# Hymba layer on eight cores: output projection and MLP turned to feature-by-token, weight tiles stationary in fp32

### Which function is being tuned?

```python
def layer_output(x, fo, go, z, w_gnorm, w_o, ln2, w_up, w_down):
    ...
    mix = jnp.concatenate([fo..., go...], axis=-1)
    h = x + mix @ w_o
    u = jax.nn.relu(rmsnorm(h, ln2) @ w_up)
    return h + (u * u) @ w_down

def prompt_layer(...), sample_layer(...):      # the same weights
    ...
y_prompt = rmsnorm(yp, ln_f)
y_sample = rmsnorm(ys, ln_f)
```

### What was edited?

The output projection and the MLP compute output feature by token. The weight tiles are stationary, 128 x 128 at a time, in plain fp32, and 130 columns move: the 128 prompt tokens, the sample token and one column of zeros. The separate path of the sample token, the split into high and low parts and the transposes of the hidden activations are gone. Hidden features go in groups of three tiles: one VectorE instruction applies ReLU and the token factor to a group, one on ScalarE squares it, and the multiplications of group g by the up weights are issued ahead of those of group g - 1 by the down weights. Sums of squares over features are 8 matmuls against a matrix of ones, and the token factor is Ln followed by Exp. The ring has 29 buffers of 512 KB in place of 8; nine of the tiles are loaded in earlier stages. The output is written feature by token and turned on the host. The diff, cut to its core:

```diff
-HALF = 512
-NQ = D_FF // P
-NCH = D_FF // HALF
-PER = HALF // P
-STREAM = [("up", 0, _i) for _i in range(PER)]
-for _c in range(1, NCH):
-    STREAM += [("up", _c, _i) for _i in range(PER)] + [("dn", _c - 1, _i) for _i in range(PER)]
-STREAM += [("dn", NCH - 1, _i) for _i in range(PER)]
+NF = D_FF // P
+TRI = 3
+NG = (NF + TRI - 1) // TRI
+def members(g):
+    return list(range(TRI * g, min(TRI * (g + 1), NF)))
+STREAM = [("up", f) for f in members(0)]
+for _g in range(1, NG):
+    STREAM += [("up", f) for f in members(_g)] + [("dn", f) for f in members(_g - 1)]
+STREAM += [("dn", f) for f in members(NG - 1)]
 POS = {t: j for j, t in enumerate(STREAM)}
...
+        slot_at = [RING_A + 16384 + 4096 * i for i in range(3)] + [CK_AT + 4096 * i for i in range(4)] + [NAT_PLACE + 4096 * i for i in range(2)]
+        EARLY = len(slot_at)
+        slot_at += [ACT_AT + 4096 * i for i in range(12)] + [X_AT + 4096 * i for i in range(4)] + [XT_AT + 4096 * i for i in range(4)]
+        N_RAW = len(slot_at)
+        raw_c = [place(f"raw_c{i}", [P, D], a) for i, a in enumerate(slot_at)]
...
+            def load_mlp(j):
+                kind, f = STREAM[j]
+                if j >= N_RAW:
+                    sp.wait_ge(mlp_done, j - N_RAW + 1)
+                if kind == "up":
+                    sp.dma_start(raw_c[j % N_RAW].rearrange("p (k m) -> p k m", m=P), wup[f]).then_inc(mlp_in[j % N_RAW], 16)
+                else:
+                    sp.dma_start(raw_c[j % N_RAW][:, :], wdn[f]).then_inc(mlp_in[j % N_RAW], 16)
+            for j in range(3):
+                load_mlp(j)
             sp.wait_ge(aux_taken, taken(("ot", 0)))
...
+            sp.wait_ge(aux_taken, taken(("so", 0)))
+            sp.wait_ge(qg_ready, 1)
+            sp.dma_start(xo_t[:, :, :], xT[:, :, OWN0:TOK]).then_inc(xo_in, 16)
+            for j in range(3, 7):
+                load_mlp(j)
+            sp.wait_ge(prod_ready, 1)
+            for j in range(7, EARLY):
+                load_mlp(j)
...
-            for j in range(6):
+            for j in range(EARLY, EARLY + 6):
                 load_mlp(j)
             sp.wait_ge(s_ready, NT)
             sp.dma_start(ssm_o, ST[:, :, :]).then_inc(out_done, 16)
 
             sp.wait_ge(s_made, NT)
-            for j in range(6, len(STREAM)):
+            for j in range(EARLY + 6, len(STREAM)):
                 load_mlp(j)
...
-            for j in PARTS:
-                if j == PARTS[2]:
-                    pool.wait_ge(mix_ready, 1)
-                    pool.wait_ge(out_done, 6 * 16)
-                if MODES[j] == "P":
-                    mlp_low(pool, j)
...
+            def square_third(b, n):
+                act.wait_ge(h_ready, n)
+                act.activation(thirds(sq_t, b), thirds(h_t, b), ACT.Square).then_inc(sq2_ready, 1)
+            def token_factors(i, bank):
                 act.wait_ge(ss2_made, i + 1)
-                act.activation(st2[:, 5:6], PS[:, 7, 48 + i:49 + i], ACT.Sqrt, scale=1.0 / D, bias=eps[:, :]).then_inc(std2_ready, 1)
...
+                act.activation(rs_t[:, :], PS[:, bank, 0:NO], ACT.Ln, scale=1.0 / D, bias=eps[:, :]).then_inc(ln_done, 1)
+                act.wait_ge(ln_done, i + 1)
+                act.activation(rs_t[:, :], rs_t[:, :], ACT.Exp, scale=-0.5).then_inc(rs2_ready, 1)
+            for b in range(3):
+                square_third(b, b + 1)
+            token_factors(0, 3)
+            for g in range(NG):
+                n = len(members(g))
+                act.wait_ge(z_ready, g + 1)
+                if g >= 4:
+                    act.wait_ge(mlp_done, POS["dn", members(g - 4)[-1]] + 1)
+                act.activation(u_t[g % 4][:, 0:n, :], z_t[g % 2][:, 0:n, :], ACT.Square).then_inc(u_ready, 1)
+            for b in range(3):
+                square_third(b, 3 + b + 1)
+            token_factors(1, 7)
...
-            def sample(dst, w, col_s, fresh, lag):
-                if counted[0] > lag:
-                    dve.wait_ge(samp_step, counted[0] - lag)
-                if fresh:
-                    dve.tensor_scalar(dst, w, col_s, None, ALU.mult).then_inc(samp_step, 1)
-                else:
-                    dve.scalar_tensor_tensor(dst, w, col_s, dst, ALU.mult, ALU.add).then_inc(samp_step, 1)
-                counted[0] += 1
-            sample_wo(H, KT)
...
-                w = raw_c[:, j % N_RAW, :]
-                if kind == "up":
-                    if i == 0 and c >= 2:
-                        dve.wait_ge(u_sums, c - 1)
-                    for f in range(2):
-                        sample(acc_u[:, c % 2, :], w[:, f * HALF:(f + 1) * HALF], a2s[:, 2 * i + f:2 * i + f + 1], i == f == 0, 0)
-                else:
-                    for f in range(2):
-                        sample(acc_d[:, f, :], w[:, f * HALF:(f + 1) * HALF], us[:, PER * c + i:PER * c + i + 1], (c, i) == (0, 0), 1)
...
+            def columns(i):
+                return prm[:, i:i + KT].unsqueeze(2).to_broadcast([P, KT, NO])
+            def factors(n):
+                return rs_t[:, :].unsqueeze(1).to_broadcast([P, n, NO])
+            dve.wait_ge(xo_in, 16)
+            for b in range(3):
+                dve.wait_ge(wo_done, b + 1)
+                dve.tensor_tensor(thirds(h_t, b), out_bank(1, b), thirds(xo_t, b), ALU.add).then_inc(h_ready, 1)
+                dve.wait_ge(h_ready, b + 1)
+                dve.tensor_tensor(thirds(a2_t, b), thirds(h_t, b), thirds(columns(PR_LN2), b), ALU.mult).then_inc(a2_ready, 1)
+            dve.wait_ge(lf_out, 16)
+            dve.wait_ge(rs2_ready, 1)
+            for g in range(NG):
+                n = len(members(g))
+                dve.wait_ge(mlp_done, POS["up", members(g)[-1]] + 1)
+                if g >= 2:
+                    dve.wait_ge(u_ready, g - 1)
+                dve.scalar_tensor_tensor(z_t[g % 2][:, 0:n, :], PS[:, g % 3, 0:n * NO].rearrange("p (t c) -> p t c", c=NO), 0.0, factors(n),
+                                         ALU.max, ALU.mult).then_inc(z_ready, 1)
+            for b in range(3):
+                dve.wait_ge(dn_made, b + 1)
+                dve.tensor_tensor(thirds(h_t, b), out_bank(4, b), thirds(h_t, b), ALU.add).then_inc(h_ready, 1)
+            for b in range(3):
+                dve.wait_ge(h_ready, 3 + b + 1)
+                dve.tensor_tensor(thirds(a2_t, b), thirds(h_t, b), thirds(columns(PR_LNF), b), ALU.mult).then_inc(yl_ready, 1)
+            dve.wait_ge(yl_ready, 3)
             dve.wait_ge(rs2_ready, 2)
...
+            for i in range(2):
+                dve.tensor_tensor(a2_t[:, 4 * i:4 * i + 4, :], a2_t[:, 4 * i:4 * i + 4, :], factors(4), ALU.mult).then_inc(y_ready, 1)
...
+            def wo_tile(t, k0, k1):
+                for k in range(k0, k1):
+                    last = pe.matmul(PS[:, 1 + t // 3, NO * (t % 3):NO * (t % 3 + 1)], wo_t[k][:, chunk(t)], mix[:, k, :], start=(t % 3 == 0 and k == 0),
+                                     stop=(k == KT - 1), skip_group_check=True)
+                return last
...
+                        pe.wait_ge(aux_taken, taken(("spv", 0)))
+                        for t in range(2):
+                            wo_tile(t, 0, H)
+            for t in range(2, 4):
+                wo_tile(t, 0, H)
             pe.wait_ge(oq_ready, 1)
...
+                last = pe.matmul(PS[:, 7 * f, 0:2 * NO], ones[:, :], OQ[:, 2 * f:2 * f + 2, :].rearrange("p h c -> p (h c)"), start=True, stop=True)
             last.then_inc(oss_made, 1)
...
+            for t in range(4, KT):
+                wo_tile(t, 0, H)
             pe.wait_ge(mix_ready, 1)
...
+            for t in range(KT):
+                last = wo_tile(t, H, KT)
+                if t % 3 == 2 or t == KT - 1:
+                    last.then_inc(wo_done, 1)
+            def up_tile(g, f, k):
+                i = f % TRI
+                w = raw_c[POS["up", f] % N_RAW]
+                return pe.matmul(PS[:, g % 3, NO * i:NO * (i + 1)], w[:, chunk(k)], a2_t[:, k, :], start=(i == 0 and k == 0), stop=(k == KT - 1),
+                                 skip_group_check=True)
+            def down_tile(f, t):
+                w = raw_c[POS["dn", f] % N_RAW]
+                return pe.matmul(PS[:, 4 + t // 3, NO * (t % 3):NO * (t % 3 + 1)], w[:, chunk(t)], u_t[f // TRI % 4][:, f % TRI, :],
+                                 start=(f == 0 and t % 3 == 0), stop=(f == NF - 1), skip_group_check=True)
...
+            def square_sums(i, bank):
+                for b in range(3):
+                    pe.wait_ge(sq2_ready, 3 * i + b + 1)
+                    for k in range(3 * b, min(3 * b + 3, KT)):
+                        last = pe.matmul(PS[:, bank, 0:NO], ones[:, :], sq_t[:, k, :], start=(k == 0), stop=(k == KT - 1))
+                last.then_inc(ss2_made, 1)
+            def up(g):
+                for f in members(g):
+                    mlp_loaded(pe, POS["up", f])
+                if g >= 3:
+                    pe.wait_ge(z_ready, g - 2)
+                if g == 0:
+                    for k in range(KT):
```

(176 more changed lines are left out.)

158 lines of the change are left out of this document (13 added, 145 removed).

### Where does the old version spend its time?

The page is one execution under the profiler, slowest core; times in us unless marked ns, Lnnn a source line. Parts: engine busy times, 40 slices in busy tenths (PEclk is TensorE's granted clock), DMA queues, the critical chain, the costliest instruction groups (busy, mean ns, idle before and its releaser), DMA issues.

```text
span 661.4 us, 7797 instructions; the slowest of 8 cores (644.4 to 661.4 us)
## 1 busy us (share of the span) xinstructions
PE 526.3 (80%) x3000; PEld 451.4 (68%) x3000; DVE 409.5 (62%) x593; ACT 238.3 (36%) x337; POOL 242.6 (37%) x145
## 2 busy tenths in 40 slices
PE   0139986998998999999996995999769657865864
PEld 0039986987998989898986994985446434643554
DVE  0698585556467243535011372237799999999996
ACT  1654426666345633132213211124243224223421
POOL 2135211113200261111107725472075468456751
PEclk9998996999999999999999796599698789777967
DMA  5801100222458541001406535656056546754620
GB/s 133 224 32 33 64 11 22 63 64 65 113 167 263 160 128 33 33 1 67 93 1 208 161 97 160 192 206 254 21 187 211 169 161 203 213 185 150 203 96 32
DMA packets 59294, 80.67 MB, mean 122 GB/s; under 512 B 15964, under 2 KB 43760, under 8 KB 59256
## 3 DMA queue, kind: packets, MB, share of 16 engines
q1 hardware_dynamic: 50904, 72.54, 35.4%
q0 software_dynamic: 1536, 4.21, 2.0%
q10 hardware_dynamic: 6816, 3.41, 1.7%
HBM read 71.19 MB, written 8.96 MB: 121 GB/s over the span
## 4 chain that ended last, share of the span: by engine, by line
DVE 41%; PE 37%; issue 7%; ACT 6%; DMA 6%; another core or an unknown queue 2%; SPq 0%; DVEq 0%; ACTq 0%
DVE acc_u L1371 14%; DVE acc_d L1371 7%; PE PS L1609 6%; PE PS L1610 6%; PE PS L1614 6%; DVE acc L1096 4%; DMA x_all<-xT 3%; DVE x_all L1030 2%; DMA bv_d<-nat 2%; DVE acc_o L1316 2%; DVE acc_u L1369 1%; PE PS L1508 1%; PE PS L1668 1%; PE PS L1692 1%
## 5 line engine op out<-in xcount | busy, mean ns | idle before, releaser
L405 POOL TENSOR_TENSOR lo_c<-raw_c,hi_c 128x1024 fp32r<-128x1024 f32 x41 | 110.3, 2712 | 93.0 <-ACT hi_c L950 93.0
L1609 PE MATMUL PS<-act_hi,hi_a 128*128 128x342 f32 x384 | 127.1, 335 | 0.9 <-ACT hi_a L731 0.9
L1610 PE MATMUL PS<-act_lo,hi_a 128*128 128x342 f32 x384 | 123.1, 325 | 0.0
L416 POOL TENSOR_TENSOR lo_a<-raw_a,hi_a 128x1024 fp32r<-128x1024 f32 x16 | 41.5, 2594 | 213.8 <-ACT hi_a L731 213.8
L1371 DVE SCALAR_TENSOR_TENSOR acc_u<-raw_c,a2s,acc_u 128x512 f32<-128x512 f32 x56 | 96.1, 1717 | 2.8
L1609 PEld LDWEIGHTS PS<-act_hi,hi_a 128*128 128x128 f32 x384 | 74.2, 193 | 2.1 <-issue 2.0
L1610 PEld LDWEIGHTS PS<-act_lo,hi_a 128*128 128x128 f32 x384 | 74.4, 194 | 1.0 <-issue 1.0
L950 ACT ACTIVATE hi_c<-raw_c 128x1024 fp32r<-128x1024 f32 x41 | 42.3, 1053 | 79.3 <-DMA raw_c<-wup 52.3
L1614 PE MATMUL PS<-act_hi,lo_a 128*128 128x342 f32 x384 | 68.5, 321 | 0.0
L1815 PE MATMUL PS<-hi_c,uT_lo 128*128 128x512 f32 x64 | 27.3, 517 | 48.5 <-DVE uT_lo L1436 48.5
L1614 PEld LDWEIGHTS PS<-act_hi,lo_a 128*128 128x128 f32 x384 | 62.3, 190 | 0.0
(11 more groups left out here) (334 smaller groups left out, 1034.7 us busy)
## 6 DMA issues: line engine op xcount, KB each, us to landing
raw_c<-wup SPq DMA_DIRECT2D x32, 512.0 KB, 4.2
raw_c<-wdn SPq DMA_DIRECT2D x32, 512.0 KB, 4.4
raw_a<-win SPq DMA_DIRECT2D x23, 512.0 KB, 4.8
x_all<-xT SPq DMA_DIRECT2D x3, 1368.0 KB, 21.4
wo_t<-wo SPq DMA_DIRECT2D x8, 512.0 KB, 10.4
spare_a<-win SPq DMA_DIRECT2D x6, 512.0 KB, 7.4
kn_d<-nat SPq DMA_DIRECT2D x4, 512.0 KB
kn_g<-kn_d SPq DMA_DIRECT2D x8, 256.0 KB, 5.0
```

What stands on the lines that cost most here:

```text
L405: eng.tensor_tensor(lo_c[i][:, :], raw_c[:, j % N_RAW, :], hi_c[i][:, :].bitcast(F32), ALU.subtract).then_inc(m_lo[mode], 1)
L416: eng.tensor_tensor(lo, raw, hi.bitcast(F32), ALU.subtract).then_inc(w_lo_done, 1)
L1609: pe.matmul(out, hi[:, k, 0:m], act_hi[:, k, cs], start=(k == 0), stop=False)
L1610: pe.matmul(out, hi[:, k, 0:m], act_lo[:, k, cs], start=False, stop=False)
```

### How long did it take before?

| stretch of the span, us | PE busy | DVE busy | ACT busy | POOL busy | granted TensorE clock | GB/s of this core |
|---|---|---|---|---|---|---|
| 240 to 280 | 40.00 | 20.17 | 8.34 | 10.62 | 0.96 | 53 |
| 280 to 320 | 40.00 | 17.08 | 11.97 | 4.88 | 1.00 | 43 |
| 360 to 400 | 37.70 | 18.29 | 10.38 | 21.69 | 0.87 | 142 |
| 432 to 436 | 4.00 | 2.41 | 0.43 | 3.92 | 1.00 | 411 |
| 440 to 444 | 4.00 | 0.69 | 1.92 | 3.84 | 1.00 | 0 |
| 470 to 472 | 2.00 | 0.72 | 1.21 | 0.00 | 0.50 | 0 |
| 500 to 520 | 13.65 | 19.55 | 6.98 | 13.09 | 0.84 | 184 |
| 540 to 580 | 31.21 | 38.99 | 12.42 | 22.46 | 0.79 | 210 |
| 580 to 620 | 26.94 | 39.07 | 11.57 | 22.74 | 0.79 | 186 |

### Faster or slower?

The kernel now needs 10.7% less time.

The kernel after takes 586.78 us (median of 5 runs, 584.94 to 591.02) against 656.52 us before (5 runs, 653.69 to 656.57): ratio 0.893, 95% interval 0.889 to 0.897. The profiled execution's slowest core (core 1) has a span of 585.0 us.

What follows compares the result with a forecast made beforehand. TensorE was to become the bound in place of VectorE: MLP from near 467 to 584 us at full clock, plus 8 for clock, 592 against 652.75. That saves 60 us from 656.6, giving 597 us, range 582 to 620.

Steps and rivals of the forecast that it cites:

- VectorE bounds the MLP before: In the MLP of the kernel before, VectorE was taken as the bound, busy 39 of every 40 us while TensorE has gaps.
- Its 96.1 and 56.9 us are the sample's work, which the change removes: In the MLP, VectorE's time goes to the sample token's multiply-adds, 96.1 us up and 56.9 us down; all are removed.
- 117 us of TensorE work in the MLP, 0.226 us a matmul: In the MLP after, 512 fp32 matmuls of 130 columns plus 8 for sums of squares, 0.226 us each, take 117 us.
- From the mixed activations being ready to the MLP 8.5 us in place of 16.1: Before the MLP: activations ready at 458.5 us, then 7.2 us projection and about 1.3 us; start near 467, not 474.6.
- The 1.3 us put down for residual and norm weight: Between the output projection's 32 matmuls and the MLP, residual and norm weight were to add about 1.3 us.
- 8 us for a sagging clock: In the MLP, 8 us added to the full-clock end of 584 us, because an earlier fp32 stretch had clock 0.87.
- Tail unchanged, three more steps against no column sums: After the MLP, the tail of 8.7 us was to stay about as it is.
- Transfers keep up: MLP weights need at most a 512 KB tile per 1.8 us, 290 GB/s; little waiting expected, 411 GB/s having been drawn.
- TensorE held at 1.2 GHz for the whole stage, the way to slower: Rival: matmuls cost 0.45 us, the MLP 234 us, the kernel about 705 us; chance of slower 0.03.

### Why the time fell by 70 us and what the prediction had of it

**The main cause.** In the kernel before, GpSimd's subtractions (the low parts of 41 weight tiles, 2.7 us each) and VectorE's multiply-adds for the sample token held each other up. A VectorE multiply-add of 512 columns took 0.75 us alone and up to 2.9 us while GpSimd ran. In all, 118 of them kept VectorE busy 153 us; without GpSimd's subtractions the same 118 took 84 us. So 69 us of VectorE's time in the MLP was waiting, inside the instructions, and the profile counts it as busy. The change ends this by ending the split. With the split alone removed from the kernel before, in the old orientation and with the sample still on VectorE, the ratio was 0.899; the change itself has 0.893. With the sample's multiply-adds put back into the kernel after, the time stayed (585.7 us); with 41 GpSimd subtractions beside them it rose to 647.0 us. And with the subtractions moved onto VectorE, so that the bound engine had 50 us more to do, the kernel before became faster, 618.4 us in place of 656.3 to 658.7.

**Which instructions are held up.** The Trainium skill, in "SBUF — State Buffer", section "Who interferes with whom", says that VectorE and GpSimd share one pair of ports under an exclusive lock, and that a VectorE instruction with two inputs in SBUF contends with a GpSimd instruction that reads SBUF, while one with at most one such input does not, outside its two-port modes. The traces agree: with 4 columns and both inputs in SBUF 2.15 us, with 512 columns and one input in PSUM 0.69 us, both while GpSimd subtracted.

**VectorE bounds the MLP before: right.** It was busy 39 of 40 us. **Its 96.1 and 56.9 us are the sample's work, which the change removes: wrong in what it implies.** This was the step that failed. It read duration as work; 69 of the 153 us were waits for GpSimd. The two averages stood side by side, 1717 and 988 ns for one operation and one size, and should have been asked about. The forecast came through unharmed by luck: the change takes away both partners of the collision. Had it moved the sample and kept the split, or kept both engines' work and reordered it, the same reading would have misled: with the multiply-adds cut to 8 columns and the split kept the time fell by 6% only, not by the 8 to 10% that this reading gave.

**117 us of TensorE work in the MLP, 0.226 us a matmul: right.** Measured: 0.224 us for one, 116.5 us from the first up matmul to the last residual add.

**From the mixed activations being ready to the MLP 8.5 us in place of 16.1: nearly right,** 7.3 us were measured (8.0 with the 0.7 us of the mixing itself, in place of 16.8). The 1.3 us put down for residual and norm weight overlap: the first up matmul starts at 460.31 us, as soon as the projection's last is issued, and the last residual add only at 460.51. Of the 8.8 us gained, 6.5 came with the split's removal alone (10.3 us left), because GpSimd held up the sample's sums there too: beside eight of them, 9.58 us long, the kernel before has

```profile
458.77 5.46 POOL L405 TENSOR_TENSOR lo_c<-raw_c,hi_c 128x1024 fp32r<-128x1024 f32 x2 [14.73 <-ACT hi_c L950]
```

**8 us for a sagging clock: too much.** The measured cost was nothing: TensorE was granted 1.00, the 2.4 GHz level, from 470 to 570 us on seven cores and 0.99 on the eighth. With the clock term at zero the sum would have been 68 to 69 us saved, 588 us. This term is 8 of the 10 us between the 597 us that were forecast and the 586.8 us measured; most of the rest is the overlap above. The lower clock before (0.82 over the MLP of core 2) went together with gaps of TensorE, but that the gaps brought it is not shown: with the split alone removed TensorE had no gap in the MLP on any core and was granted 1.00 on six cores but 0.82 on two, which took 146.5 and 146.7 us for it in place of 121.2. A sagging clock can thus cost more than 8 us, and why it did not sag in the kernel after stays open.

**Tail unchanged, three more steps against no column sums: right,** 8.1 us before and 8.2 us after. **Transfers keep up: right,** with 29 buffers, and with 9 TensorE had no gap either.

**TensorE held at 1.2 GHz for the whole stage, the way to slower: did not happen** in any execution of the kernel after (584.9 to 591.0 us).

**How the 71 us divide.** From the mixed activations to the end 203.6 us became 132.7. The split's removal alone brings 6.5 us before the MLP, 57.5 us in it (178.7 to 121.2) and 1.7 us behind it (8.1 to 6.4), some 66 us. The turned product, with the sample as a 129th column, brings the other 5: 2.3 us before the MLP and 4.7 us in it, less 1.8 us in the tail (6.4 to 8.2). In the MLP about 10 us of column sums and transposes go (1.28 us for each of 8 blocks of hidden features), 1.8 us of sums of squares come (8 matmuls), and the products themselves cost 115 us (512 x 0.224) in place of 110 us (128 x 0.86). On TensorE the turned fp32 product is not cheaper; what it gains is in what need no longer be done beside it.

### What carries over to other kernels?

When one operation of one size has two very different mean durations in a profile, look at what runs beside the long ones before taking its busy time as work: an engine can be busy waiting. If the partner is GpSimd and VectorE's instruction has two SBUF inputs, try the total on one engine, or take away the partner, before you take work off the bound engine; here more work on VectorE, and none on GpSimd, was 38 us faster. And a split into cheaper products pays only if the engines that make the parts have the time to spare: three fp32r products of a tile took TensorE 1.4 us in place of 1.7 us in fp32, and without them the kernel was some 65 us faster. Even with the parts made on VectorE, GpSimd idle and nothing held up, the split lost: 146.9 us for the MLP against 121.2 us without it.

### What did the runs show of the hardware that was not expected?

- A VectorE instruction on 128x4 elements took 2.15 us beside a GpSimd subtraction, 0.16 us at other times: a small instruction is held up as long as a large one. In the MLP of the kernel before the 41 subtractions cost VectorE 69 us, 1.7 us each.
- GpSimd lost much less than VectorE: in the kernel before its subtractions took 2.71 us on average and 2.36 us at the least, and 2.39 us on average beside multiply-adds of 8 columns. VectorE's multiply-adds went from 0.75 us to 1.72 (up) and 0.99 us (down) on average.
- With GpSimd idle, taking the sample's work off VectorE gave nothing (585.7 us with it, 586.8 us without), and in the kernel before giving VectorE 50 us more to do gave 38 us. The Trainium skill, in "Perfetto Trace Analysis", section "Optimizing Scalar/DVE Operations", says of these two engines that moving operations between them might not help; here moving them together onto VectorE did.
- With 9 ring buffers in the kernel after all eight cores drew 268 to 314 GB/s each, at once, from 480 to 560 us, and TensorE was busy in every microsecond of it on each.
